# Mixed attention values divided by their sums one stage later, and twelve more cache pages loaded ahead

## The edit

The probabilities stay undivided. The sums of the exponentials go to a table of 64 columns; in the next stage TensorE transposes the table, VectorE takes reciprocals, they go to DRAM, come back spread over the partitions, and GpSimd multiplies the prompt columns of the mixed values. Twelve places that are used once, in the weights' buffers, the sample probabilities and their transposes, take pages 10 to 21 as soon as the query and key projections are made; the ring of 26 follows behind them, and the normalised inputs are reloaded in order from page slots 30 and 31.

```diff
...
         e.c_rows = nc.dram_tensor("c_rows", (H, SEQ), F32, kind="Internal").ap()
+        e.sum_rows = nc.dram_tensor("sum_rows", (H * TT, P), F32, kind="Internal").ap()
+        e.sums = e.sb("sums", [P, H * TT])
         dram = lambda name, shape, dt=F32: nc.dram_tensor(name, shape, dt, kind="Internal").ap()
...
 RING = PAGES_KEPT + PAGES_OVER_XN
+EARLY_PAGES = 12
+FIRST_RING = RING + EARLY_PAGES
 SLOT = 8
...
     ck_loaded = [sem(f"ck_loaded{b}") for b in range(2)]
-    scored, biased, exped, weighed = sem("fox_scored"), sem("fox_biased"), sem("fox_exped"), sem("fox_weighed")
+    scored, biased, exped = sem("fox_scored"), sem("fox_biased"), sem("fox_exped")
     turned_lo, turned_hi, kept_lo, kept_hi = (sem("fox_turned_lo"), sem("fox_turned_hi"), sem("fox_kept_lo"),
...
 
+        early = [(e.oaT.rearrange("p h n -> p (h n)")[:, NT:NT + 6 * W].rearrange("p (i n) -> p i n", n=W), 6),
+                 (probT_d[:].rearrange("p k n -> p (k n)")[:, 0:4 * W].rearrange("p (i n) -> p i n", n=W), 4),
+                 (prob_d[:, PAST + NS - 2 * W:].rearrange("p (i n) -> p i n", n=W), 2)]
+
+        def pages_at(i, n):
+
+            if i >= FIRST_RING:
+                i = (i - FIRST_RING) % RING
+                i += EARLY_PAGES if i >= PAGES_KEPT else 0
+            if i < PAGES_KEPT:
+                return kept_pages[:, i:i + n]
+            i -= PAGES_KEPT
+            for region, m in early:
+                if i < m:
+                    return region[:, i:i + n]
+                i -= m
+            return over_xn[:, i:i + n]
+
         def place(i):
-
-            i = i % RING
-            return kept_pages[:, i] if i < PAGES_KEPT else over_xn[:, i - PAGES_KEPT]
+            return pages_at(i, 1)[:, 0]
 
         def pair(i):
-            i = i % RING
-            return kept_pages[:, i:i + 2] if i < PAGES_KEPT else over_xn[:, i - PAGES_KEPT:i - PAGES_KEPT + 2]
+            return pages_at(i, 2)
+
+        def freed_by(i):
+
+            return (i - (FIRST_RING if i < FIRST_RING + PAGES_KEPT else RING)) // SLOT + 1
 
...
                 n = sp.value_load(table[0:1, entry(i):entry(i) + 1], min_val=0, max_val=a["cache_v"].shape[0] - 1)
-                if i >= RING:
-                    sp.wait_ge(pages_used, (i - RING) // SLOT + 1)
+                if i >= FIRST_RING:
+                    sp.wait_ge(pages_used, freed_by(i))
                 src = (a["cache_kT"][ds(n, 1)].squeeze(0) if is_key(i)
...
             load_gates(sp, 0)
+            sp.wait_ge(made, 2 * HP)
+            for i in range(PAGES_KEPT, PAGES_KEPT + EARLY_PAGES, 2):
+                load_page(i)
             for t in range(NTT):
...
             sp.wait_ge(spilled, 16)
-            for i in range(PAGES_KEPT, RING, 2):
+            for i in range(PAGES_KEPT + EARLY_PAGES, FIRST_RING, 2):
                 load_page(i)
...
                 sp.dma_start(ckb[:, 1, s], e.c_rows[2 + s:3 + s, :].to_broadcast([P, SEQ])).then_inc(ck_loaded[1], 16)
-            for i in range(RING, len(SLOTS) // 17 * 16 * SLOT, 2):
-                if i == RING + CHUNKS * SLOT:
+            for i in range(FIRST_RING, len(SLOTS) // 17 * 16 * SLOT, 2):
+                if i == FIRST_RING + CHUNKS * SLOT:
                     sp.wait_ge(d_biased, 1)
...
             sp.dma_start(e.w_first, a["w_in"][8 + RW_FIRST]).then_inc(e.w_first_loaded, 16)
-            for b, used in ((3, 30), (0, 32), (1, 32), (2, 32)):
+            for b, used in ((0, 30), (1, 30), (2, 31), (3, 31)):
                 sp.wait_ge(pages_used, used)
...
             def load_page(i):
-                if i >= RING:
-                    pool.wait_ge(pages_used, (i - RING) // SLOT + 1)
+                if i >= FIRST_RING:
+                    pool.wait_ge(pages_used, freed_by(i))
                 fetch(place(i), pages_of(a["cache_kT"] if is_key(i) else a["cache_v"]),
...
                                     bounds_check=a["cache_lfT"].shape[0] - 1, oob_is_err=False).then_inc(lf_loaded, 16)
-            pool.memset(qs[:], 0.0).then_inc(qs_zero, 1)
             pool.wait_ge(table_loaded, 16)
...
             pool.tensor_scalar(index[:], table[:], float(PAGE), e.c("token")[:, 0:1], ALU.mult, ALU.add).then_inc(index_set, 1)
+            pool.memset(qs[:], 0.0).then_inc(qs_zero, 1)
             pool.wait_ge(lf_loaded, 16)
...
                 load_page(i)
+            pool.wait_ge(made, 2 * HP)
+            pool.wait_ge(lf_stored, 16)
+            for i in range(PAGES_KEPT + 1, PAGES_KEPT + EARLY_PAGES, 2):
+                load_page(i)
             pool.wait_ge(v_made, NTT)
             pool.wait_ge(spilled, 16)
-            for i in range(PAGES_KEPT + 1, RING, 2):
+            for i in range(PAGES_KEPT + EARLY_PAGES + 1, FIRST_RING, 2):
                 load_page(i)
...
                 if kind != "first":
-                    first = RING + page_slot(g, kind, n) * SLOT
+                    first = FIRST_RING + page_slot(g, kind, n) * SLOT
                     for i in range(first + 1, min(first + SLOT, NB * NPG * 2), 2):
...
                     pe.wait_ge(k_kept, NTT)
-                pe.wait_ge(weighed, 2 * u + s + 1)
+                pe.wait_ge(exped, 2 * u + s + 1)
                 if u + s:
...
             def weigh(u, s):
-                n = (UNITS_A[u][1] + 1) * P
+
+                p, t = UNITS_A[u]
+                n, at = (t + 1) * P, (2 * p + s) * TT + t
                 act.wait_ge(biased, 2 * u + s + 1)
                 act.activation(prob[:, u % 2, s, 0:n], prob[:, u % 2, s, 0:n], ACT.Exp, scale=-1.0,
-                               bias=stat[:, u % 2, s, 0:1], accum_out=stat[:, u % 2, s, 1:2]).then_inc(exped, 1)
+                               bias=stat[:, u % 2, s, 0:1], accum_out=e.sums[:, at:at + 1]).then_inc(exped, 1)
 
...
 
-            def normalise(u, s):
-                n, mine = (UNITS_A[u][1] + 1) * P, stat[:, u % 2, s]
-                dve.wait_ge(exped, 2 * u + s + 1)
-                st.then(dve, dve.reciprocal(mine[:, 2:3], mine[:, 1:2]))
-                dve.tensor_scalar(prob[:, u % 2, s, 0:n], prob[:, u % 2, s, 0:n], mine[:, 2:3], None,
-                                  ALU.mult).then_inc(weighed, 1)
-
             def keep_high(u, s):
...
                 dve.wait_ge(k_stored[b], 16 * ((NTT + 1 - b) // 2))
-            normalise(0, 0)
-            normalise(0, 1)
             for u in range(NU):
...
                     slot(x)
-                if u + 1 < NU:
-                    normalise(u + 1, 0)
-                    normalise(u + 1, 1)
             keep_out(1, 0)
...
     made, kept = sem("rw_made"), sem("rw_kept")
-    loaded, shifted, stored = sem("lora_loaded"), sem("rw_shifted"), sem("shift_stored")
+    loaded, shifted, stored = sem("lora_loaded"), sem("rw_shifted"), sem("front_stored")
     last_kept = sem("shift_kept")
...
     gate_kept, gate_stored = sem("rw_gate_kept"), sem("rw_gate_stored")
+    kept_sums, loaded_sums, divided = sem("sums_kept"), sem("sums_loaded"), sem("oa_divided")
+    sums_turned = e.steps["pe"]
     l_made, l_masked, l_stored = sem("rw_l_made"), sem("rw_l_masked"), sem("rw_l_stored")
...
     GATES = 4
-    BACK = (6, 7, 0, 1, 2, 3, 4, 5)
+    BACK = range(KD)
     at_z, at_a, at_s, at_b = ({u + 6 * p: p for p in range(HP)} for u in (4, 5, 6, 9))
...
         keep = sb("keep", [P, NT], BF16)
+        over_sums = sb("over_sums", [H * TT, P])
         pp = [ps(f"rw_pp{b}", [P, 2, 512]) for b in range(2)]
...
             sp.dma_start(lora[64:P, :], a["a2"]).then_inc(loaded, 16)
+            sp.wait_ge(kept_sums, 1)
+            sp.dma_start(e.sum_rows, over_sums[:]).then_inc(stored, 16)
+            sp.wait_ge(stored, 16)
+            by_head = e.sum_rows.rearrange("(h t) q -> h (t q)", t=TT)
+            for p in range(HP):
+                for s in range(2):
+                    sp.dma_start(e.obT[feature_half(s), p, 0:SEQ], by_head[2 * p + s:2 * p + s + 1, :].to_broadcast([DH, SEQ])
+                                 ).then_inc(loaded_sums, 16)
             for n in range(3, len(ORDER) + GATES // 2):
...
             sp.dma_start(a["shift_out"], last[:]).then_inc(stored, 16)
-            sp.wait_ge(stored, 16)
+            sp.wait_ge(stored, 32)
             sp.wait_ge(gate_stored, 16 * GATES)
...
 
+        @block.gpsimd
+        def _(pool):
+            pool.wait_ge(loaded_sums, 16 * H)
+            for p in range(HP):
+                pool.tensor_tensor(e.oaT[:, p, 0:SEQ], e.oaT[:, p, 0:SEQ], e.obT[:, p, 0:SEQ], ALU.mult).then_inc(divided, 1)
+
         @block.tensor
         def _(pe):
+            sums_turned.done(pe.transpose(qp[0:H * TT, 0, 0:P], e.sums[:], e.c("ident")))
+
             def quarter_products(weights, source):
...
                         pe.wait_ge(loaded, 48)
+                        pe.wait_ge(kept_sums, 1)
                     quarter_products(lora[0:64, p * P:(p + 1) * P], e.u[0:64, 12]).then_inc(made_z, 1)
...
                     act.wait_ge(made_b, p + 1)
+                    act.wait_ge(divided, p + 1)
```

(2 more changed lines are left out.)

## The program it belongs to

```python
u = rmsnorm(x, norm_mix) @ w_in              # q, k, v, forget gate | RWKV columns | gates
s = einsum('bqhd,bkhd->bhqk', q, k) * DH ** -0.5
s = s + c_q[..., :, None] - c_k[..., None, :]     # cumulated log forget gates
p = softmax(where(k_pos <= q_pos, s, -inf))       # 8 heads of 64
o_a = einsum('bhqk,bkhd->bqhd', p, v)        # prompt: own keys; samples: 16 cache pages of 128 and own keys
o_b, shift, state = rwkv_branch(u_rw, ...)
x = x + (g_a * (o_a @ p_a) + g_b * (o_b @ p_b)) @ w_o
x = x + hier_moe(rmsnorm(x, norm_ffn)); y = rmsnorm(x, norm_final)
```

## Baseline

| | |
|---|---|
| median of 3 runs | 1761.42 us |
| profiled execution, its time and its span | 1757.64 us, 1755.9 us |
| TensorE busy | 1568.5 us (89%) |
| VectorE, ScalarE, GpSimd busy | 648.9, 370.5, 313.8 us |
| mean granted TensorE clock | 0.951 |
| TensorE busy, 340 to 360 us and 460 to 480 us | 13.11 and 20.00 of 20 us |
| granted clock in the same stretches | 0.83 and 1.00 |

### Profiler output for the unedited kernel

The page is one execution under the profiler, slowest core; times in us unless marked ns, Lnnn a source line. Parts: engine busy times, 40 slices in busy tenths (PEclk is TensorE's granted clock), DMA queues, the critical chain, the costliest instruction groups (busy, mean ns, idle before and its releaser), DMA issues. The chain is left out here.

```text
span 1755.9 us, 29380 instructions
## 1 busy us (share of the span) xinstructions
PE 1568.5 (89%) x12210; PEld 913.7 (52%) x12210; DVE 648.9 (37%) x1392; ACT 370.5 (21%) x728; POOL 313.8 (18%) x380
## 2 busy tenths in 40 slices
PE   7999987878999999999979998999999299999960
PEld 4664444444687888767757764444555133333310
DVE  4103245545235567434533321442225311111117
ACT  3002133334223232012211111120102021111113
POOL 3000254554000000142232200000001411111101
PEclk9999999999999999999989998999999599999985
DMA  6601598896410101442131116325303379999927
GB/s 217 243 6 38 176 329 292 293 319 221 173 36 24 37 24 43 95 125 71 55 78 44 56 42 268 135 62 181 155 36 118 106 281 409 404 401 395 399 94 292
DMA packets 97445, 297.38 MB, mean 169 GB/s; under 512 B 27592, under 2 KB 37960, under 8 KB 86784
## 3 DMA queue, kind: packets, MB, share of 16 engines
q1 hardware_dynamic: 71424, 229.61, 35.7%
q0 software_dynamic: 24592, 61.59, 10.8%
q10 hardware_dynamic: 1296, 4.29, 0.7%
HBM read 256.64 MB, written 46.65 MB: 173 GB/s over the span
## 5 line engine op out<-in xcount | busy, mean ns | idle before, releaser
L1129 PE MATMUL rw_pp<-rows,rw_w 128*128 128x264 f32 x960 | 218.4, 388 | 0.0
L1438 PE MATMUL gate_p<-rows,gate_w 128*128 128x352 f32 x672 | 207.0, 464 | 0.4 <-DMA gate_w<-in_w_in 0.4
L1129 PEld LDWEIGHTS rw_pp<-rows,rw_w 128*128 128x128 f32 x960 | 182.2, 191 | 33.8 <-issue 2.8
L1438 PEld LDWEIGHTS gate_p<-rows,gate_w 128*128 128x128 f32 x672 | 125.7, 190 | 72.5 <-ACT u_rw L1588 5.2
L2478 PE MATMUL moe_gu<-wgu,rows 128*32 128x512 f32 (+1 forms) x640 | 124.7, 615 | 2.7 <-DMA wgu<-in_we_gu 1.4
L2478 PE MATMUL moe_gu<-late,rows 128*32 128x512 f32 (+1 forms) x640 | 122.6, 599 | 0.0
L2173 PE MATMUL x_p<-late 128*128 128x512 f32 x256 | 114.3, 601 | 3.5 <-PEq L198 3.5
L1403 POOL DMA_DIRECT2D t_ring<-t_blocks x128 | 69.5, 551 | 140.7 <-DVE tt L1657 134.6
L2173 PEld LDWEIGHTS x_p<-late 128*128 128x128 f32 x256 | 48.2, 193 | 59.0 <-issue 59.0
L896 DVE CUSTOM_DVE_ANT_0 fox_work<-fox_a,fox_work 128x1024 f32<-128x1024 f32 (+7 forms) x64 | 47.1, 754 | 73.9 <-PE fox_a L579 24.3
L2266 POOL DMA_INDIRECT expert_table<-ent,slot x18 | 18.0, 998 | 293.9 <-DVEq L2388 289.1
(11 more groups left out here) (419 smaller groups left out, 2412.2 us busy)
## 6 DMA issues: line engine op xcount, KB each, us to landing
wgu<-in_we_gu SPq DMA_DIRECT2D x16, 2048.0 KB, 20.8
late<-in_we_gu SPq DMA_DIRECT2D x16, 2048.0 KB
wd<-in_we_down SPq DMA_DIRECT2D x16, 1024.0 KB, 9.8
late<-in_we_down SPq DMA_DIRECT2D x16, 1024.0 KB, 14.0
rows<-in_cache_v SPq DMA_DIRECT2D x44, 256.0 KB
gate_rows<-u_rw SPq DMA_DIRECT2D x54, 176.0 KB, 1.9
rows<-in_cache_kT SPq DMA_DIRECT2D x34, 256.0 KB
mix_gate<-gate_rows SPq DMA_DIRECT2D x16, 528.0 KB
```

The source lines that it names most:

```text
L1129: mm = pe.matmul(pp[u % 2][:, c, 0:QN], w[:, n % 2, k, :] if n else e.w_first[:, k, :], e.xnT[:, k, at:at + QN], start=(i == 0), stop=(i = ...
L1438: mm = pe.matmul(out[:, 0:GATE_N], gw[:, j % 2, k, :], e.xnT[:, k, at], start=(k == 0), stop=(k == KD - 1))
```

## Forecast, written ahead of the run

In the attention over prompt and cache, TensorE was taken to set the pace, idling on the chain through VectorE, not on pages. Gains 18 + 3 - 4 - 1 = 16 us gave 1745 us, 1733 to 1755 in 8 of 10 cases.

## Measured

Run time stayed within half a per cent, up by 0.44%.

The changed kernel takes 1768.91 us, the median of 17 runs (1763.03 to 1775.74), against 1760.49 us before (17 runs on the same chips). The ratio of the two is 1.0044, 95% interval 1.0031 to 1.0058: slower, where 1745 us was forecast. The profiled execution after took 1761.01 us with a span of 1759.4 us; its TensorE is busy 1566.7 us (89%) and its VectorE 609.5 us, 39 us less than before. The division did leave VectorE.

A forecast was written before the change was run, and what follows sets the result against it.

The forecast's parts named there:

- starting the ring twelve pages later: Before the attention loop: twelve early pages, about 9 us of transfer, do little by themselves but let the loop run ahead.
- The other way that the prediction named: Attention loop tied to page transfers: nothing comes back, early pages delay key and value stores, 1766 us; slower given 0.04.
- The waits before the transposes: Attention loop, TensorE before the first transposes of the probabilities: of 26.8 us of waits, two thirds come back, 18 us.
- VectorE answering sooner: Attention loop: less-loaded VectorE returns turned sample probabilities sooner; 3 us gained of 8.1 us of waits.
- Pages coming late: Attention loop: a faster loop asks for pages faster, so part of the gain becomes waits for pages; 4 us subtracted.
- The division in the next stage: Next stage: one transpose, a 2 MB broadcast and four GpSimd multiplications have tens of microseconds before use; 1 us charged.

## Afterwards

### Why the prediction was wrong

**The main cause.** The kernel became slower because the loads of the forget gates for the second four sample groups, four transfers that SyncE issues ahead of one fixed page of its loop, were left tied to the start of the ring. The ring starts 12 pages later, so they went out ahead of page 102 instead of page 90, behind pages whose places come free only when the first two slots of values have been used. VectorE needs the gates within the first of these slots. It waited 18.9 us for them, and TensorE stood 17.6 us before the mixing matmuls. With the gates' loads put back ahead of page 90 the same kernel took 1748.51 us, 0.9961 of the kernel before beside it (0.9934 to 0.9989), instead of 1.0044. With nothing changed in the kernel before but these loads, moved to page 102, it took 1772.3 us, a ratio of 1.0093 (1.0061 to 1.0124). The two ratios of the changed kernel, each taken beside the kernel before, are 0.83% apart, about 14.6 us of 1760, and the loop in the traces differs by 15.6 us.

**The step that failed: that starting the ring twelve pages later costs nothing but page time.** The prediction said of the early pages that they do little by themselves but let the loop run ahead. Its sum priced their transfers and 4 us for late pages, and put at nothing whatever else is issued from the same loop on SyncE. What it put at nothing cost about 14.6 us. The early pages do little by themselves only while the gates keep their place (2.8 us gained). The condition of the gates' loads was in the diff. Counting slots would have shown it: page 100 needs 10 slots used, VectorE sums the gates in slot 9. No duration was needed for that. In the kernel before, 271.12 us for the issue against 283.06 us for the first sum showed how little room there was.

The Trainium skill, "DMA: Bandwidth & Descriptors", section "Anatomy of one DMA — SWDGE (gpsimd) path", says that the DMA engines don't wait on semaphores and that the wait takes place on the issuing sequencer before it dispatches. The trace agrees, for GpSimd and for SyncE: GpSimd stood 11.47 us until 279.14 us and SyncE issued nothing for 12.6 us (265.89 to 278.52 us), the DMA share from 260 to 280 us fell to 0.49, and the gates stood in SyncE's program behind the pages that it waited for.

**The other way that the prediction named** was a loop tied to its page transfers, at 1766 us. That is near the measured 1768.91 us, but by luck: the matmuls that read pages from the rows region waited 0.0 us in the changed kernel, and its loop started at 203.41 us against 203.69 us before, so the early pages did not delay its start either.

**The waits before the transposes, 18 us of gain taken.** The prediction laid 26.8 us of waits before the first transposes of the probabilities to the division and took two thirds as gain. The reading was right in the main, and the size of the gain was not. With the division moved alone these waits fell from 29.0 to 15.3 us (2.0 us of the 29.0 were waits for ScalarE). But the mixing matmuls then waited 17.6 us instead of 9.5, and the key matmuls 6.0 instead of 1.9. The loop became 4.8 us shorter in the trace, and the timed ratio is 0.9996 (0.9971 to 1.0021): no gain clear of the noise.

**VectorE answering sooner, 3 us taken.** The prediction expected the copies of the turned sample probabilities to come sooner from a VectorE with less to do. With the division moved alone the waits on them were 9.6 us, not less than the 8.1 us before. With early pages as well, and the gates in time, they were 2.4 us, but the same matmuls then waited longer for other things, 15.5 us in all against 9.5 before. No gain of this term is seen.

**Pages coming late, 4 us charged.** This fits the division alone, where the waits before the keys in the ring rose by 4.1 us, and was too much for the whole change, where they were 0.1 us with the gates in time. That is what the early pages are for. Whether the two parts help each other is not shown: in the loop of one trace each they give 4.8 and 4.6 us alone and 13.2 us together, but the timed gains are 0.7 and 2.8 us alone and 6.9 us together, and the interval of the last (1.9 to 11.6 us) holds the sum of the other two. No run varied the pages' lead alone.

**The division in the next stage, 1 us charged.** No cost of it is shown. From its first projection matmul to the first matmul of the stage behind it, that stage took 271.95 us before and 271.38 us after. The four GpSimd multiplications took 9.28 us and were done at 487 us, 29 us into the stage. With the division moved alone the stage took 274.84 us, 2.9 us more than before. But with the early pages alone, and no division in it, it took 273.47 us. In both its start, at 452 to 456 us, ran at a granted clock of about 0.6 (0.61 and 0.57), where the kernel before had 1.00 from 456 to 460 us. So the excess goes with the clock; no run separates the two.

**The sum without the mistake.** With the gates in time the timed gain is 0.39%, 6.9 us (1.9 to 11.6 us; the two medians are 9.1 us apart), where 16 us was forecast; the direction would have held, the size not. The loop of the profiled execution gave more, 13.2 us, but that execution was the fastest of its ten. In the same way the trace of the changed kernel shows only 3.5 us of loss in the span, while the timed ratio means 7.7 us; where the other 4 us lie in the slower executions stays open.

### What to carry to other kernels

When a ring or a prefetch distance changes, list everything that is issued from the same loop at a fixed index, and for each ask in slots, not in microseconds, which release it now stands behind and which use it must precede. A load that stands behind a waiting one in the same program is late however small it is: here four loads of gates, 1 MB in all, cost about 14.6 us. And take a removed wait as gained only when the next wait on the same engine has been read too: with the division moved alone, 13.7 us fewer before the transposes came with 12.2 us more elsewhere.

### What was not expected of the hardware

In the changed kernel the gates, issued within 2.85 us, were used 9.9 us after the last issue (287.71 to 297.58 us). SyncE and GpSimd issued 14 pages between 278.5 and 289.3 us, which is only part of the reason. With the gates put back ahead of page 90, no transfer was issued from 268.99 us, when their issue ended, to 277.89 us, and the DMA engines were still 0.53 busy from 272 to 274 us and 0.15 from 274 to 276 us, about 6 us after the last issue. So the pages in the way account for some 4 of the 9.9 us, an estimate from these two traces that no run tests.

The stall cost TensorE more than the time in which it stood. Its last matmul ended at 281.05 us; from 284 to 288 us the granted clock was 0.52, and then 0.50, the level of 1.2 GHz. It was still 0.50 from 300 to 304 us, when the engine was busy all the time again, 0.92 from 304 to 308 us, and 1.00 from there on.
